# Router logits in four column strips of TensorE, summed and turned by a fixed 0/1 matrix, with the opening products moved into the waits

**Profiler page.** The page is one execution under the profiler, slowest core; times in us unless marked ns, Lnnn a source line. Parts: engine busy times, 40 slices in busy tenths (PEclk is TensorE's granted clock), DMA queues, the critical chain, the costliest instruction groups (busy, mean ns, idle before and its releaser), DMA issues.

```text
span 780.8 us, 10331 instructions
## 1 busy us (share of the span) xinstructions
PE 741.2 (95%) x3884; PEld 431.9 (55%) x3884; DVE 314.2 (40%) x651; ACT 193.4 (25%) x343; POOL 59.8 (8%) x111
## 2 busy tenths in 40 slices
PE   6999999999999999899999999979999999999984
PEld 2767454444344434379998997767544344434431
DVE  1526163212121112169886678866421122112215
ACT  0324021111011001066554665341210011001103
POOL 2040020000000000042221000001100000000000
PEclk9999999999999999999999999989999999999998
DMA  8956554999999999995332433059699999999992
GB/s 327 415 216 279 210 220 170 422 421 422 420 421 421 422 421 422 421 423 213 147 110 89 170 121 108 0 214 386 264 414 420 423 421 421 421 423 420 422 422 94
DMA packets 35591, 245.86 MB, mean 315 GB/s; under 512 B 4320, under 2 KB 5088, under 8 KB 7008
## 3 DMA queue, kind: packets, MB, share of 16 engines
q1 hardware_dynamic: 35552, 245.36, 77.2%
HBM read 244.29 MB, written 1.05 MB: 314 GB/s over the span
## 4 chain that ended last, share of the span: by engine, by line
PE 76%; DMA 8%; DVE 7%; SPq 4%; ACT 3%; issue 2%; DVEq 0%; ACTq 0%
PE bank L1618 23%; PE bank L1649 12%; DMA ring<-in_moe 7%; PE bank L1575 4%; SPq L442 4%; PE bank L1591 4%; PE bank L1448 4%; PE bank L1677 3%; PE bank L1679 3%; PE bank L1678 3%; PE bank L1436 2%; PE bank L1816 2%; PE bank L1392 2%; PE bank L1817 2%; PE bank L1818 2%
## 5 line engine op out<-in xcount | busy, mean ns | idle before, releaser
L1165 DVE TENSOR_TENSOR arena<-arena,bank 128x512 f32<-128x512 f32 x16 | 11.0, 689 | 221.1 <-ACT arena L744 221.1
L1618 PE MATMUL bank<-ring,x_tok 128*64 128x512 f32 x384 | 86.1, 596 | 4.3 <-DMA ring<-in_moe 4.3
L1649 PE MATMUL bank<-ring,arena 128*64 128x512 f32 x384 | 85.0, 595 | 0.0
L1618 PE MATMUL bank<-ring,xT 128*64 128x512 f32 x384 | 84.0, 593 | 0.7 <-issue 0.7
L1679 PE MATMUL bank<-xT_r,w_lo 128*128 128x256 f32 x248 | 69.9, 282 | 0.0
L744 ACT ACTIVATE arena<-bank 128x512 f32<-128x512 f32 x16 | 9.6, 599 | 228.9 <-PE bank L1618 228.9
L1618 PEld LDWEIGHTS bank<-ring,x_tok 128*64 128x64 f32 x384 | 26.4, 137 | 60.0 <-issue 49.9
L1618 PEld LDWEIGHTS bank<-ring,xT 128*64 128x64 f32 x384 | 27.5, 137 | 54.1 <-issue 53.8
L1649 PEld LDWEIGHTS bank<-ring,arena 128*64 128x64 f32 x384 | 26.5, 137 | 49.6 <-issue 48.0
L1677 PE MATMUL bank<-xT_r,w_hi 128*128 128x256 f32 x168 | 49.0, 292 | 0.0
L1678 PE MATMUL bank<-w_hi 128*128 128x256 f32 x168 | 47.5, 283 | 0.0
(11 more groups left out here) (307 smaller groups left out, 1246.4 us busy)
## 6 DMA issues: line engine op xcount, KB each, us to landing
ring<-in_moe SPq DMA_DIRECT2D x144, 1024.0 KB, 17.7
arena<-in_moe SPq DMA_DIRECT2D x48, 1024.0 KB, 20.8
ring<-in_mlstm SPq DMA_DIRECT2D x24, 1024.0 KB, 5.4
ring<-in_mla_o SPq DMA_DIRECT2D x1, 4096.0 KB, 24.7
ln_gb<-in_ln SPq DMA_DIRECT2D x4, 1024.0 KB, 13.4
ring<-in_mla_ukv SPq DMA_DIRECT2D x1, 2048.0 KB, 15.5
ring<-in_mla_in SPq DMA_DIRECT2D x3, 576.0 KB, 8.0
ring<-in_mla_uq SPq DMA_DIRECT2D x1, 1536.0 KB, 11.3
```

The source lines that it names most:

```text
L1618: last = mm(bank[4 + m][side[e], :], xg[:, k, side[e]], w[:, m, e], start=(k == 0), stop=(k == DC - 1), skip_group_check=True)
L1649: last = mm(bank[5 - half][side[e], :], E.hT[:, f, side[e]], w[:, ff, e], start=(f == 0), stop=(f == FC - 1), skip_group_check=True)
```

**Starting point.**

| what | value |
|---|---|
| median of 3 runs | 783.13 us |
| profiled execution: time | 782.89 us |
| profiled execution: span | 780.8 us |
| TensorE matmul (PE) busy | 741.2 us, 95% |
| VectorE (DVE) busy | 314.2 us, 40% |
| ScalarE (ACT) busy | 193.4 us, 25% |
| chain that ended last | PE 76%, DMA 8%, DVE 7% |
| granted TensorE clock | 0.992 of full speed |

**Computes.**

```python
def grouped_moe(x, router_w, router_b, w_gate, w_up, w_down):
    B, S, _ = x.shape                       # 1, 256; router_w is 1024 x 16, float32
    scores = jax.nn.sigmoid((x @ router_w).astype(jnp.float32))
    sel = (scores + router_b.astype(jnp.float32)).reshape(B, S, N_GROUPS, EXPERTS_PER_GROUP)
    top_vals, top_idx = lax.top_k(sel, TOP_K)
    group = jnp.argmax(jnp.sum(top_vals, axis=-1), axis=-1)
    idx = jnp.take_along_axis(top_idx, group[..., None, None], axis=2)[..., 0, :]
    expert_ids = group[..., None] * EXPERTS_PER_GROUP + idx
    w = jnp.take_along_axis(scores, expert_ids, axis=-1)
    w = w / jnp.sum(w, axis=-1, keepdims=True)
    gate = jnp.einsum('bsk,bske->bse', w, jax.nn.one_hot(expert_ids, N_EXPERTS, dtype=jnp.float32)).astype(x.dtype)
    y = jnp.zeros_like(x)
    for e in range(N_EXPERTS):
        h = jax.nn.silu(x @ w_gate[e]) * (x @ w_up[e])
        y = y + gate[..., e:e + 1] * (h @ w_down[e])
    return y
```

**Modification.** The logits of chunk k go to column strip k mod 4 of the array, 32 columns wide (the 16 router columns padded with zeros), so that a bank holds four partial sums on 128 partitions. ScalarE copies them to SBUF; two products with a fixed 128 x 16 matrix of zeros and ones add the four strips and turn the result to tokens x experts; the sigmoid follows there and its output is read by VectorE in place of a copy. The order of work on TensorE and ScalarE changes, the sigmoid's table is called for ahead, and 7 unread products are issued where there were 14. The matrix strip_sum is made by GpSimd at the start. Its space comes from the buffer ye_half, which now shares h.

```diff
-        router_w = sb("router_w", [P, DC, EXPERTS])
+        router_w = sb("router_w", [P, DC, STRIP])          # STRIP = 32, STRIPS = 4
+        strip_sum = sb("strip_sum", [P, EXPERTS])
...
             # GpSimd, at the start
+            own.did(nc.gpsimd.tensor_tensor(strip_sum[:, :], ident[:, 0:EXPERTS], ident[:, STRIP:STRIP + EXPERTS],
+                                            ALU.add))
+            for j in range(2, STRIPS):
+                own.settle()
+                own.did(nc.gpsimd.tensor_tensor(strip_sum[:, :], strip_sum[:, :],
+                                                ident[:, j * STRIP:j * STRIP + EXPERTS], ALU.add))
...
             # ScalarE
                 rstd_root(2 * layer, 0)
+                turned_x(2 * layer, 0)
+                rstd_root(2 * layer, 1)
                 leading_part(0)
-                rstd_root(2 * layer, 1)
-                turned_x(2 * layer, 0)
                 turned_x(2 * layer, 1)
+                own.did(nc.scalar.activation(act_stats[:, 5:6], eps[:, :], ACT.Sigmoid))
+                act.wait_ge(sem("logits"), layer + 1)
+                nc.scalar.copy(E.strips, bank[LOGITS_BANK[layer]][:, 0:S]).then_inc(sem("strips"), 1)
+                act.wait_ge(sem("scores"), layer + 1)
+                nc.scalar.activation(E.sc.rearrange("p t e -> p (t e)"), bank[SCORES_BANK][:, 0:TC * EXPERTS],
+                                     ACT.Sigmoid).then_inc(sem("scores_T"), 1)
                 leading_part(1)
-                act.wait_ge(sem("logits"), layer + 1)
-                nc.scalar.activation(E.scT[0:EXPERTS], bank[LOGITS_BANK[layer]][0:EXPERTS, 0:S], ACT.Sigmoid
-                                     ).then_inc(sem("scores_T"), 1)
...
                 def expert_pair(g, c):
                     act.wait_ge(sem(s + "used"), g * PAIR_UNITS + DC)
+                    act.wait_ge(sem(s + "ye1"), g + 1)
                     nc.scalar.activation(E.h, bank[4][:, :], ACT.Silu).then_inc(sem(s + "silu"), 1)
...
             # VectorE
-                dve.wait_ge(sem("scores"), layer + 1)
-                scores = bank[SCORES_BANK][:, 0:TC * EXPERTS].rearrange("p (t e) -> p t e", t=TC)
-                own.did(V.tensor_copy(E.sc, scores))
-                own.did(V.tensor_tensor(E.sel, scores, router_b[:, :].unsqueeze(1).broadcast_to([P, TC, EXPERTS]),
+                dve.wait_ge(sem("scores_T"), layer + 1)
+                own.did(V.tensor_tensor(E.sel, E.sc, router_b[:, :].unsqueeze(1).broadcast_to([P, TC, EXPERTS]),
                                         ALU.add))
...
             # TensorE
                     for k in range(DC):
-                        last = mm(bank[LOGITS_BANK[layer]][0:EXPERTS, t * P:(t + 1) * P], router_w[:, k, :],
-                                  xT[:, k, t * P:(t + 1) * P], start=(k == 0), stop=(k == DC - 1))
+                        j = k % STRIPS
+                        last = mm(bank[LOGITS_BANK[layer]][j * STRIP:(j + 1) * STRIP, t * P:(t + 1) * P],
+                                  router_w[:, k, :], xT[:, k, t * P:(t + 1) * P], start=(k < STRIPS),
+                                  stop=(k >= DC - STRIPS), skip_group_check=True)
...
                 turn_x(2 * layer, 0)
                 start_sum(0, 0)
+                logits(0)
                 start_sum(0, 1)
-                logits(0)
                 turn_x(2 * layer, 1)
                 logits(1).then_inc(sem("logits"), 1)
+                pe.wait_ge(sem("strips"), layer + 1)
+                for t in range(TC):
+                    last = mm(bank[SCORES_BANK][:, t * EXPERTS:(t + 1) * EXPERTS], E.strips[:, t * P:(t + 1) * P],
+                              strip_sum[:, :], start=True, stop=True)
+                last.then_inc(sem("scores"), 1)
                 start_sum(1, 0)
-                pe.wait_ge(sem("scores_T"), layer + 1)
-                for t in range(TC):
-                    last = nc.tensor.transpose(bank[SCORES_BANK][:, t * EXPERTS:(t + 1) * EXPERTS],
-                                               E.scT[0:EXPERTS, t * P:(t + 1) * P], ident[0:EXPERTS, 0:EXPERTS])
-                last.then_inc(sem("scores"), 1)
                 start_sum(1, 1)
 
                 pe.wait_ge(sem("x_hi"), layer * TC + 1)
-                unread(14, bank[5])
+                unread(7, bank[5])
```

More of the change, by code:

```diff
@@ L57 @@
 QUAD = 4
+STRIP = 32
+STRIPS = P // STRIP
 ALPHA = (2.0 * 2) ** 0.25
@@ L161, in build_trunk @@
         extra_pairs_at = sb("extra_pairs_at", [P, 4], I32)
-        arena_floats = 20064
+        arena_floats = 19904
         arena_at = aligned_base()
@@ L267, in build_trunk @@
             h = v(FF)
-            scT = h[:, 0:S]
+            strips = h[:, 0:S]
             hT = v(FC, 2 * SLOTS)
-            ye_half = v(FF)
+            ye_half = h
             assert v.at <= arena_floats - (MOE_RING - RING) * UNIT, v.at
@@ L763, in moe @@
                 ys = [bank[b][:, :] for b in LN.moe[1]]
-                spent = (E.h, E.ye_half)
+                spent = (E.h, E.hT.rearrange("p f s -> p (f s)"))
                 for half in range(2):
@@ L1899 @@
     arrays["ln"] = np.stack([get("ln_g"), get("ln_b")], 2).reshape(4, 2, D)
-    arrays["router_w"] = get("router_w").reshape(DC, P, EXPERTS).transpose(1, 0, 2)
+    router_w = get("router_w").reshape(DC, P, EXPERTS).transpose(1, 0, 2)
+    arrays["router_w"] = np.concatenate([router_w, np.zeros((P, DC, STRIP - EXPERTS), np.float32)], 2)
     arrays["router_b"] = get("router_b")
```

**After the run.** New time over old: 1.0068, so slower.

| what | before | after |
|---|---|---|
| median | 782.86 us (5 runs, 782.02 to 783.27) | 787.86 us (5 runs, 787.10 to 790.72) |
| ratio to before | | 1.0068, 95% interval 1.0048 to 1.0088 |
| profiled execution: span | 780.8 us | 785.7 us |
| granted TensorE clock, mean | 0.992 | 0.981 |
| first layer: statistics of tile 1 to first expert product | 19.05 us | 21.19 us |

The kernel became slower by 0.68%, about 5.3 us; the medians differ by 5.0 us. The last two lines of the table measure the stretch that the change works on: from the start of VectorE's last statistics in front of the router (at 105.81 before, 104.58 after, and 540.59 and 542.53 in the second layer) to the start of the first expert product. The two layers lose 2.14 and 2.90 us there, 5.04 us together, and the spans differ by 4.9 us.

A forecast was written before the change was run, and what follows sets the result against it. Each layer was taken as bound by one chain from the norm to the first expert product; an earlier bias (1.8 us) and fewer unread products bring the places about 2.35 us earlier, 4.7 us over two layers: 778.5 us, range 776.8 to 780.8 us.

The forecast's parts named there:

- Its x is ready at 109.71: Router, first term: x of tile 1 ready at 109.71 us, while TensorE is still in the logits of tile 0.
- ScalarE's new wait and GpSimd's steps at the start end before they are needed: Side costs of the change: ScalarE's new wait and the few GpSimd steps at the start were to delay nothing.
- The clock as the strongest way to a slower kernel: TensorE's clock falls through gather and first pair, about 786 us; slower by over 0.2% was given 0.04 in all.
- Turning of tile 1, 0.65 us earlier: Router, first term: with tile 0's logits moved ahead and shorter, tile 1's logits start about 0.65 us before 111.91.
- The logits, 1.91 us to 0.9 us: Router, second term: four overlapping strips cut the 16 logit records from 1.91 us to 0.9 us, 1.0 us less.
- Strip copy, products and sigmoid, 1.2 us in a row: Router, third term: these steps take about 1.2 us in a row, where sigmoid, wait and turn took 1.4 us.
- The places 2.35 us earlier: Router, fourth term: halved unread products end near 116.8, just after a mask at 116.6; places about 2.35 us earlier.
- The gain reaches the end in full: Whole kernel: an earlier end of the router chain starts TensorE and weight transfers earlier; two layers give 4.7 us.

**Why the prediction was wrong.**

The forecast was 778.5 us, faster by 4.7 us; measured were 787.86 us, slower by 0.68%. The main cause is a hold of VectorE by GpSimd that the change's new order of ScalarE brought about: two VectorE operations took far longer than before because a GpSimd subtraction ran beside them. A fall of TensorE's clock came on top and ate what the rest of the change gave. With ScalarE's two roundings of x put back to their old places and all else of the change kept, the kernel took 782.8 us (ratio 1.0004); with the rounding of tile 0 moved behind the copy of turned x in the kernel before, 788.3 us (ratio 1.0067).

**"Its x is ready at 109.71", the x of tile 1: this is the step that failed.** I took every duration of VectorE from the old trace while the change moved a neighbour. ScalarE's rounding of tile 0 moved behind the copy of turned x. GpSimd's subtraction of 2.34 us, which forms x_lo from the rounded x, followed it, and landed 0.22 us ahead of the two operations that finish this x: 3.33 us instead of 1.41 us. Counted from the last statistics of tile 1, x was ready after 5.83 us instead of 3.90 us. The same happened to tile 1: its rounding moved behind the sigmoid, its subtraction into the ranking, and an operation of 0.19 us took 1.91 us. Together the two holds are 3.6 us per layer. The Trainium skill's page "SBUF — State Buffer", section "Who interferes with whom", says that a VectorE instruction with two SBUF inputs contends with a GpSimd instruction that reads SBUF, and that the one issued first makes the other wait; the traces agree, 2.67 us for an operation of 0.74 us, and the subtraction itself kept its 2.34 to 2.45 us. The sum had no term for the move of the two roundings, nor for what they release on GpSimd.

**ScalarE's new wait and GpSimd's steps at the start end before they are needed.** GpSimd's steps did (by 6.3 us, and their result is first used at 113.87 us). The wait, the one in each expert pair, did not leave the stage alone: the load of ScalarE's next table now stands behind the first pair's products, and TensorE waits four times for about 0.5 us on VectorE, where it had no such wait. No cost shows, as the first layer's expert stage took 208.03 us, against 208.31 us before.

**The clock as the strongest way to a slower kernel, given as 786 us.** That the clock would fall was right in kind and far too lightly weighed. I named half the unread products and the shorter logits as its cause and expected the fall in the gather. With the roundings back and no hold left, the clock still fell (granted 0.60 in 5 us of the first layer's router and 0.66 in 5 us of the second's). In the first layer TensorE had waits of 0.79 and 0.88 us ahead of tile 1's logits there and one of 1.14 us behind them, and the logits between took 0.77 us where they had taken 1.91 us. That ate what the strips gave: the kernel took 782.8 us, and 780.3 us once unread products filled those waits, with the clock at 1.00 in both routers. By itself the fall thus led to 782.8 us and not to 786 us; that the measured 787.86 us lies near 786 us is chance, as the holds made the difference. Take as the router's stretch the time from the last statistics of tile 1 to the first expert product, summed over both layers: 38.1 us before the change and 43.1 us with it. Feeding TensorE's gaps shortens it from 38.6 to 34.8 us where the holds are gone, and from 43.1 to 40.3 us where they are left in; in these traces the slow clock thus costs 3.8 and 2.9 us. The Trainium skill's page "TensorE: Matmul & The Clock Gate", section "What's actually happening", has the slow clock as the default and activity as what lifts it; the trace agrees, as the only edit between a clock of 0.60 and one of 1.00 was work that nobody reads.

**Turning of tile 1, 0.65 us earlier.** Right where x is on time: with the rounding of tile 0 put back, the logits of tile 1 began 5.49 us after the last statistics, against 6.10 us before, 0.61 us earlier.

**The logits, 1.91 us to 0.9 us.** Right in direction, and better: 0.64 us at full clock for the same 16 records. Four strips overlap; 1.91 over 0.64 is 3.0. The Trainium skill's page "TensorE: Matmul & The Clock Gate", section "Measured speedup vs the span model", gives a measured speedup of 2.38 for three column tiles; no run here has three, and the gain of four agrees in direction.

**Strip copy, products and sigmoid, 1.2 us in a row.** With the rounding of tile 0 put back it was 1.37 us, from the end of the logits at 110.69 to the bias at 112.06. The bias then comes 1.93 us earlier than before, where I had 1.8 us: the better logits made up for this term.

**The places 2.35 us earlier.** Not reached: the second hold makes the mask late, and the slow clock stretches the opening and the unread products (in the second layer of the changed kernel they are what the places wait for). With the holds gone and TensorE's gaps filled it was 1.87 us; there the rounding of tile 1 stands ahead of the load of the sigmoid's table, and the strip copy began only 0.9 us past the end of the logits.

**The gain reaches the end in full.** Not settled. The two router stretches lost 5.04 us and the span 4.9 us. With the holds gone and the gaps filled the stretches gained 3.3 us, and the kernel was 2.7 us faster by its ratio of 0.9965; but the execution that was traced, 782.24 us where the median is 780.28 us, had a span only 0.3 us shorter than before, as it lost 2.35 us between the two stretches.

How the loss adds up, by the stretches of both layers: with the roundings back and TensorE fed the change gives -3.3 us; with TensorE fed but the holds left in it is +2.2 us, so the holds add 5.5 us (the unread products stand at other places in the two); as the change was made, with the clock falling, it is +5.0 us, so the clock adds 2.9 us. The 5.5 us are less than twice 3.6 us, and the two delays of 0.9 us by the table load, which only the kernel without holds pays, make up most of the difference. The times give the holds a larger share: from 0.9965 to 1.0054 of the kernel before, about 7.0 us, is the step from fed without holds to fed with them, and from 1.0054 to 1.0068, about 1.1 us with overlapping intervals, the step to the change as it was made. The trace of the kernel with the holds and TensorE fed is its fastest execution, with a mean granted clock of 0.994 where the other nine had 0.986 to 0.991, so its stretches leave out clock time that the others had. That the holds are the larger part both counts show; the exact split stays open.

What stays open besides: outside the router these traces differ by up to 2.6 us from the first expert product to the second layer's last statistics (415.73 us before, 416.76 us in the changed kernel, 418.36 us with both roundings back). The change edits this part too, by ScalarE's new wait in the expert pairs, but the expert stage took about the same time (208.31, 208.03 and 208.17 us). Behind it, with both roundings back, the granted clock was 0.82 and 0.84 in the two windows of 5 us from 415 to 425 us, where it was 1.00 before. Whether the change has a part in that was not tested. Nor was the change tried with both roundings back and 14 unread products instead of 7, which would show whether the halving alone brought the clock down.

**What to carry to other kernels.**

An operation moved on one engine moves what it releases on another: before moving it, list what the GpSimd operation that it releases will now run beside, and keep it off VectorE operations with two SBUF inputs on the critical path. A VectorE operation with more than its usual length at unchanged shape is the mark of such a hold (here 1.91 us instead of 0.19 us); it counts as busy, so no wait is shown. Where TensorE's work is made shorter between waits, count what is left to do in them: here the clock fell even without the holds, and feeding the gaps turned an even result (782.8 us) into a gain (780.3 us).

**What the runs showed of the hardware.**

- A hold lasted about until the GpSimd operation ended, for a small VectorE operation as for a large one: a 128x32 operation of 0.19 us took 1.91 us and ended 0.04 us after GpSimd's subtraction, and a 128x512 operation of 0.74 us took 2.67 us and ended 0.55 us after it. In the changed kernel a reduction with one input that began at 116.38, with GpSimd's subtraction running since 116.16, kept its 0.29 us, and in the kernel before an addition with one of its inputs in PSUM kept its 0.69 us beside a subtraction.
- The fall of TensorE's clock can be shifted without being avoided. With ten unread products in the changed kernel's longest gap, the 2.7 us for which TensorE waited ahead of the turning of tile 1, the fall came about 11 us later, in the gather, whose pairs of records then took 0.63 us instead of 0.40 us, and the time did not improve (789.2 us).
- With both roundings put back, and so without holds, the clock fell in the first layer when TensorE had had only short waits in that router, of 0.79 and 0.88 us; the ten microseconds around and behind the fall ran at a granted clock of 0.60 and 0.72. With only the rounding of tile 0 put back, the same two waits were followed by five microseconds at 1.00, so these waits do not decide it alone.
